# The next layer's first modulation, made one chunk per scan in place of six ahead of the scans

**Profiler page.** How to read it: one execution, slowest core, us unless ns; L and a number is a source line. 1 busy time by engine, 2 the same in 40 slices (tenths; PEclk the granted TensorE clock), 3 DMA queues, 4 the chain that set the end, 5 groups by cost and what they waited for, 6 DMA issues and landing times.

```text
span 2683.5 us, 48355 instructions
## 1 busy us (share of the span) xinstructions
PE 2254.8 (84%) x19922; PEld 1679.7 (63%) x19922; DVE 1162.3 (43%) x1905; ACT 694.2 (26%) x1216; POOL 351.1 (13%) x389
## 2 busy tenths in 40 slices
PE   3999668887998879999549994888889987999993
PEld 1895457776787745555239852777767876555551
DVE  1457725544533622222353674455543336222224
ACT  1223423431212312222123242343222223122120
POOL 0000012120000032322100000222200002232220
PEclk9898869988999899999859986799889998999996
DMA  6333330000323379999632342100002342889886
GB/s 262 118 117 145 118 119 3 6 2 2 118 89 146 141 306 351 333 350 354 248 133 99 122 186 107 60 7 2 2 25 94 141 174 108 333 337 354 324 336 254
DMA packets 69265, 437.81 MB, mean 163 GB/s; under 512 B 23856, under 2 KB 26800, under 8 KB 37424
## 3 DMA queue, kind: packets, MB, share of 16 engines
q1 hardware_dynamic: 37504, 381.88, 36.8%
q0 software_dynamic: 28800, 37.83, 4.3%
q10 hardware_dynamic: 2736, 14.94, 1.3%
HBM read 545.96 MB, written 57.93 MB: 225 GB/s over the span
## 4 chain that ended last, share of the span: by engine, by line
PE 63%; DMA 15%; DVE 14%; issue 4%; ACT 3%; POOL 1%; SPq 0%; ACTq 0%; DVEq 0%; POOLq 0%
PE ps L1380 45%; DMA y_rows<-arena,mat 10%; PE ps L1956 8%; PE ps L1979 5%; DMA slot<-weights 2%; PE ps L1943 2%; DMA arena<-y_rows 1%; DMA h_room<-weights 1%; DVE W_lo L430 1%; DVE arena L1096 1%; DVE arena L1182 1%; DMA branches<-weights 1%; DVE arena L1080 1%; DVE arena L1336 1%; DVE arena L1001 1%
## 5 line engine op out<-in xcount | busy, mean ns | idle before, releaser
L1380 PE MATMUL ps<-arena 64*64 64x64 f32 (+5 forms) x8704 | 479.3, 249 | 92.9 <-POOL arena L531 20.4
L1380 PEld LDWEIGHTS ps<-arena 64*64 64x64 f32 (+3 forms) x8704 | 410.5, 152 | 155.5 <-issue 52.8
L1380 PE MATMUL ps<-H_hi,W_lo 128*128 128x384 f32 x768 | 270.9, 353 | 35.3 <-DVE H_lo L900 28.8
L1956 PE MATMUL ps<-arena 128*64 128x256 f32 x1408 | 268.1, 389 | 19.3 <-ACT arena L817 17.0
L1380 PE MATMUL ps<-H_lo,W_hi 128*128 128x384 f32 x768 | 264.0, 344 | 0.0
L1380 PE MATMUL ps<-H_hi,W_hi 128*128 128x384 f32 x768 | 263.9, 344 | 0.0
L424 ACT ACTIVATE W_hi<-slot 128x3072 fp32r<-128x3072 f32 x44 | 121.8, 2769 | 388.9 <-DMA slot<-weights 172.5
L531 POOL TENSOR_TENSOR arena<-arena,con 128x256 f32<-128x256 f32 x144 | 108.8, 756 | 838.4 <-ACT arena L721 577.3
L1956 PEld LDWEIGHTS ps<-arena 128*64 128x64 f32 x1408 | 155.3, 139 | 97.4 <-ACT arena L817 19.3
L430 DVE TENSOR_TENSOR W_lo<-slot,W_hi 128x3072 fp32r<-128x3072 f32 x44 | 147.8, 3358 | 146.1 <-ACT W_hi L424 145.7
L1313 DVE COPY arena<-ps 128x512 f32<-128x512 f32 x100 | 69.2, 692 | 269.1 <-DMA y_rows<-arena,mat 209.8
(11 more groups left out here) (273 smaller groups left out, 3630.5 us busy)
## 6 DMA issues: line engine op xcount, KB each, us to landing
slot<-weights SPq DMA_DIRECT2D x130, 1536.0 KB, 6.7
arena<-weights SPq DMA_DIRECT2D x92, 1536.0 KB, 10.5
h_room<-weights ACTq DMA_DIRECT2D x48, 1536.0 KB
branches<-weights ACTq DMA_DIRECT2D x24, 1536.0 KB
arena<-y_rows SPq DMA_DIRECT2D x8, 1536.0 KB, 18.1
slot<-y_rows SPq DMA_DIRECT2D x4, 1536.0 KB, 8.1
mat<-params SPq DMA_DIRECT2D x3, 1664.0 KB, 16.2
h_room<-weights SPq DMA_DIRECT2D x2, 1536.0 KB, 25.8
```

Source lines behind the costliest of these rows:

```text
L1380: mm = eng.matmul(*args, **kw)
L1956: mm = eng.matmul(ps[o, 2 + i % 2, 0:256], XT[:, i % 2, k, o], w[h][0][:, k * 256:(k + 1) * 256], start=(k == 0), stop=(k == KD - 1))
```

**Timings so far.**

| what | value |
|---|---|
| median of 3 runs | 2676.57 us (2674.57 to 2688.27) |
| the profiled execution | 2685.56 us |
| its span, first to last instruction | 2683.5 us |
| PE busy | 2254.8 us (84%) |
| DVE busy | 1162.3 us (43%) |
| ACT busy | 694.2 us (26%) |
| POOL busy | 351.1 us (13%) |
| mean granted clock of PE | 0.904 |

**Computes.**

```python
def trunk_layer(x, cvec, P, l, ctx=None, rope=None):
    mod = jnp.dot(jax.nn.silu(cvec), P['mod_w'][l]) + P['mod_b'][l]      # (6 * 1024) columns
    sh1, sc1, gt1, sh2, sc2, gt2 = jnp.split(mod[:, None, :], 6, axis=-1)
    h = rms_norm(x, P['norm1_g'][l]) * (1 + sc1) + sh1
    z = jnp.dot(h, P['w_in'][l])
    ...                                            # attention, gating
    for d in range(2):                             # RWKV: a recurrence over time
        ...
        s_fin, o_d = wkv_scan(s_init[d], r_h, heads(w_d), k_d, v_h, kk, heads(a_d), reverse=(d == 1))
    ...
    x = x + gt1 * jnp.dot(merged, P['w_out'][l])
    h2 = rms_norm(x, P['norm2_g'][l]) * (1 + sc2) + sh2
    return x + gt2 * moe(h2, P, l), ...
```

**Patch.** The loop of six chunks leaves its place ahead of the scans. Scan n (0 to 5) makes chunk `MOD_B + n`: `mod_chunk` at level 2 into bank 5, between `pair_grams(n, 0)` and `level_x(n, 2, 0)`, and `mod_turn` at level 3 into six columns of bank 7, behind `pair_grams(n, 2)`. ACT copies the row behind its two Y copies of level 2. DVE copies the six columns to their place in `next_mod` behind `mask_grams(n, 2)` (`keep_next`). New waits on PE keep the banks apart: for the next scan's decays (`decay_ready`) ahead of the chunk, for its rates (`rate_ready`) ahead of the turn (in the last scan both are replaced or left out), and for `modb_ready` ahead of `residue(n)` and, in the last scan, ahead of `bonus_and_gate(0)`. The semaphore `mod_row_filled` is gone; the last product of a chunk, here and in the attention, raises `slot_taken` instead, which both frees the slot and tells ACT that the row is made.

```diff
@@ scalar
                 def mod_rows(c, bank):
-                    eng.wait_ge(mod_row_filled, c + 1)
+                    eng.wait_ge(slot_taken[(C_MODB + c) % SLOTS], (C_MODB + c) // SLOTS + 1)
                     do(eng.activation(mod_row[:, c % 2, :], ps[:, bank, 0:3 * P], ACT.Copy), mod_row_ready)
...
-                for c in range(MOD_B, MOD_B + MOD_A):
-                    mod_rows(c, 6 + c % 2)
...
+                        if lv == 2:
+                            mod_rows(MOD_B + n, 5)
@@ vector
-                eng.wait_ge(modb_filled, MOD_B + 1)
-                do(eng.tensor_copy(next_mod[:, :, :], ps[:, 5, 0:6 * MOD_A].rearrange("p (m g) -> p m g", g=2)), modb_ready)
+                def keep_next(n):
+
+                    eng.wait_ge(modb_filled, MOD_B + n + 1)
+                    do(eng.tensor_copy(next_mod[:, 3 * n:3 * n + 3, :], ps[:, 7, NEXT_AT:NEXT_AT + 6].rearrange("p (m g) -> p m g", g=2)),
+                       modb_ready)
+
...
                     mask_grams(n, 2)
+                    keep_next(n)
                     invert(n, 3, 0)
@@ tensor
                     if k1 == KD:
-                        mm.then_inc(mod_row_filled, 1)
+                        mm.then_inc(slot_taken[(C_MODB + c) % SLOTS], 1)
...
-                        if m == 0:
-                            mm.then_inc(slot_taken[(C_MODB + c) % SLOTS], 1)
...
-                for c in range(MOD_B, MOD_B + MOD_A):
-                    mod_chunk(c, 6 + c % 2)
-                    if c > MOD_B:
-                        mod_turn(c - 1, 5, 6 * (c - 1 - MOD_B))
-                mod_turn(MOD_B + MOD_A - 1, 5, 6 * (MOD_A - 1)).then_inc(modb_filled, 1)
...
                     eng.wait_ge(gram_ready, 8 * n + 8)
+                    eng.wait_ge(modb_ready, MOD_B + n + 1)
...
                     if j:
                         eng.wait_ge(bonus_done, 2 * j)
                         eng.wait_ge(outgate_ready, j)
+                    else:
+                        eng.wait_ge(modb_ready, MOD_B + MOD_A)
...
                         if n:
                             eng.wait_ge(r_ready, 2 * n)
-                        else:
-                            eng.wait_ge(modb_ready, MOD_B + 1)
                         decay_or_rate(n + 1, 0)
...
                     pair_grams(n, 0)
+                    if more:
+                        eng.wait_ge(decay_ready, 4 * n + 8)
+                    else:
+                        eng.wait_ge(r_ready, 2 * n)
+                    mod_chunk(MOD_B + n, 5)
                     level_x(n, 2, 0)
...
                     pair_grams(n, 2)
+                    if more:
+                        eng.wait_ge(rate_ready, 4 * n + 8)
+                    mod_turn(MOD_B + n, 7, NEXT_AT).then_inc(modb_filled, 1)
                     if not more:
                         bonus_and_gate(0)
```

More of the change, by code:

```diff
@@ L107 @@
     (17 + 3 * i, 18 + 3 * i, 19 + 3 * i) for i in range(4)] + [(29, 30)]
+NEXT_AT = 448
 SCANS = [(0, 0), (1, 0), (0, 1), (1, 2), (0, 2), (1, 1)]
@@ L324, in program @@
         hi_ready, parts_used = lsem("hi_ready"), lsem("parts_used")
-        mod_row_filled, mod_row_ready, modb_filled, modb_ready = (
-            lsem(n) for n in ("mod_row_filled", "mod_row_ready", "modb_filled", "modb_ready"))
+        mod_row_ready, modb_filled, modb_ready = (lsem(n) for n in ("mod_row_ready", "modb_filled", "modb_ready"))
         par_landed = lsem("par_landed")
```

**Predicted.** The prediction saw the wait chain mostly on TensorE, with slot loads and an ACT wait delaying the scans: 70.5 us gained less 30 us paid in scans gives 40.5, so 2636 us against the 2676.57 median; range 2620 to 2658.

**Effect.** New time over old: 0.985, so faster.

| | before | after |
|---|---|---|
| median | 2679.86 us (4 runs, 2674.57 to 2688.27) | 2640.17 us (4 runs, 2638.22 to 2643.55) |
| ratio | 1 | 0.985 (95%: 0.982 to 0.988) |
| profiled execution | 2685.56 us | 2638.22 us |
| span | 2683.5 us | 2636.2 us |
| PE busy | 2254.8 us | 2242.6 us |

The change gains 39.7 us, and the forecast was a gain of 40.5. The median lies 4 us above the forecast of 2636 and inside its range. Most of these 4 us come from the base: the forecast set out from a median of 2676.57 us (three runs), and with a fourth run that median is 2679.86.

A forecast was written before the change was run, and what follows sets the result against it.

The forecast's parts named there:

- Part 1: Ahead of the scans: without the block, first products wait only for the queries; 35.96 and 34.52 us gained, 70.5 in all.
- The clock at the start: Start of the scans: half clock before and after the change; counted as nothing, bound 5 us per layer either way.
- Part 2: Slot loads in scans and attention: over 30 us to spare in scans, no attention wait on a slot; cost zero.
- Part 3 and 4: Scans, levels 2 and 3: unhidden chunk 1.2, 0.7 or 2.1 us by scan; unhidden turn 0.5 us; 7.3 and 2.5 per layer.
- Part 5: Last scan: PE waits for keep_next, idle 3.4 us; inversion 4.15 us late, plus 1.0 us for the clock, per layer.
- The gaps hide it all: Rival, scans: gaps cover chunks and turns, only the last scan's 4.15 us stay; 2614 us, chance 0.08.
- Everything is paid at half clock: Rival, scans: every chunk and turn costs its half-clock length, 59 us in all; gain 11.5, 2665 us, chance 0.09.
- the clock falls: Rival, scans: new chunks and waits break PE's bursts and lower its clock; slower, 2710 us at 0.75, chance 0.03.
- The load isn't hidden: Rival, scans: slots come back too late, four waits of 6 us stand in the scans, 48 us; 2684 us, chance 0.02.

The follow-up runs named there:

- e8: Kernel after, plus 16 useless TensorE products in the wait ahead of the first scan; 2645.20 us, 0.987 of the kernel before.
- e9: Kernel after, plus 26 useless TensorE products in the wait ahead of the first scan; 2640.87 us, 0.986 of the kernel before.
- e7: Kernel after, but four chunks ahead of the scans again, the other two in gaps of scans 3 and 4; 2603.17 us, 0.972 of before.
- e2: Kernel after, but the slot is given back by the turn's first product as before the change; 2644.46 us, 0.987 of the kernel before.
- e1: Kernel before with its block of six chunks kept, only the slot given back by a chunk's last product; 2638.14 us against 2678.67.
- e4: Kernel after without the chunks' products, turns, row copies and keep_next in the scans, slots still loaded; 2607.65 us, 0.973 of the kernel before.
- e3: Kernel after, with the last scan's keep_next moved amid DVE's bonus products; 2636.92 us in six runs, 0.984 of the kernel before.
- e5: Kernel after, each chunk moved ahead of the first pair products, its turn ahead of level 3's second Y products; 2615.10 us, 0.975 of before.

**Why the prediction was right.**

**Part 1, the block removed.** Forecast 35.96 and 34.52 us; the two traces give 35.9 and 34.5. The step that mattered was to ask what else the first products wait for: the queries, which stood in the trace of before as a row that nobody waited for.

**The clock at the start.** Counted at nothing, and the scans began at 0.52 and 0.53. I had written that the scans start at half clock before the change too. For layer 1 that holds, but in layer 2 the first 48 instructions took 1.16 us, which is full clock, and now they take 1.98. That costs 0.8 us there, inside the bound of 5. What PE does just ahead decides, as e8 and e9 show: with 7.3 us of idle the scans began at 0.50, with 0.84 us at 1.00. Idle time right ahead isn't needed for it: in e7 products at half clock stand there without a gap, behind a wait of 4.50 us, and the scans begin at half clock as well (1.99 us).

**Part 2, the loads.** No load ends a wait of PE in the scans, and e2 shows that even the old hand-back has cover enough. But that the earlier hand-back does nothing was only half of its story. I had priced it inside the change alone, where it is indeed worth nothing; by itself it brings 40 us (e1), and I hadn't seen that the change holds two cures for one wait.

**Part 3 and 4, chunk and turn.** 1.40 and 0.76 us were forecast, 1.43 and 0.76 measured, and the part not hidden in scan 2 was 0.80 and 0.65 instead of 0.7 and 0.5. In scan 0 of layer 1 the chunk made level 2 1.32 us late (1.63, of which 0.31 stood there at level 1 already) and the turn level 3 another 0.75, instead of 1.2 and 0.5. In scan 1 the turn ran at half clock in part, and level 3 came 1.7 us later in both layers, where 0.5 was forecast. For the chunks of scans 3 and 4 I had taken the middle between full and half clock, 2.1 us each; in fact those of scan 3 ran at full and those of scan 4 at half clock.

The sum over a layer's scans, last scan with it, was forecast as 15 us; e4 gives 14.0 and 14.3 us for the stage and 32.5 us for the whole. The sum was better than its terms. Forecast were 1.7, 1.7, 1.2, 2.6, 2.6 and 5.15 us for the six scans. Against e4 they are 1.6, 3.0, 1.1, 0.2, 3.6 and 4.4 us longer in layer 1, and 1.6, -0.1, -0.3, 4.6, 3.3 and 5.1 in layer 2. The scans that miss most are those with another time at half clock than in e4: in layer 1 it is 3.4 us more in scans 1 and 4 and 3.4 less in scan 3; in layer 2 it is 3.4 less in scans 1 and 2, 6.9 more in scan 3 and 3.4 more in scan 4 and in the last. With 0.37 us taken off for each, the first five are 1.1 to 2.3 us in layer 1 and 1.0 to 2.0 in layer 2, and the last 4.4 and 3.8. So the mechanism holds. That the clock's part came out near what I had put into scans 3 and 4, and the sum within 1 us per layer, is in part luck.

**Part 5, the last scan.** Forecast: PE idle for 3.4 us, DVE's inversion 4.15 us late and 1.0 us for the clock. In layer 2 the wait was 3.31 us, and the inversions of levels 2 and 3 came 1.33 and another 4.36 us late, 5.7 in all; the half clock behind the wait made the gate 1.34 us longer. The term for the clock, 1.0 us, was 0.3 to 0.5 us too small. The Trainium skill's page "TensorE: Matmul & The Clock Gate" (section "HAM oscillation — how this bites in real kernels") tells of bursts that start slow after a wait. Here the gate behind the 3.31 us wait and the scans behind 17.6 us of idle did so, and e3 with a wait of 1.22 us ran at full clock.

**The rivals.** "The gaps hide it all" (2614 us) is out by the result, but e5 and e7 show that it was a question of place: 0.2 to 0.8 us was right for the places that the change chose, and gaps of 1.14 and 1.30 us were in the same traces. "Everything is paid at half clock" and "the clock falls" are out, with 0.92 and 0.90 over the scans and ten of twelve chunks at full clock. "The load isn't hidden" is out by e2.

**The sum.** In the two profiles the gain is 47 us of span: 69.5 up to the first mask, less 22.8 for the scans, and 0.5 in the rest. The medians give 40. The difference lies in the two profiled executions: that of before stood 5.7 us above the median of its four runs, with 27 us more at half clock in its scans than e1's, and that of after 2.0 us below its own. So what the chunks cost in the scans depends on what they are set against: 22.8 us against the profiled execution of before, 28.3 against e4, 32.9 against e1, for a forecast of 30. That 40.5 and 39.7 lie so close is, with such a spread, luck too.

**What to carry to other kernels.**

When a wait is to be removed, look first at what gives the resource back and when: one semaphore moved from the turn to the chunk brought as much as six chunks moved into the scans. Work that goes into a busy stage costs by its place, so list the gaps of the stage with their releasers and put it where the engine waits for another engine anyway; the same twelve chunks cost 28 us of the scans behind the pair products and some 8 us in the gaps around them, where the clock was higher too (24 and 10 us if both are set at e4's clock, by the estimate from e1). And work that fits beside a long instruction of another engine (here 9.8 us of reciprocal) is best left there.

**What the runs showed of the hardware.**

The granted clock of TensorE was 0.50 to 0.53 at the start of the scans after 7.3 and 17.6 us of idle and 1.00 after 0.84 us. Behind a wait of 3.31 us in the last scan it was 0.50 in both layers, and behind one of 1.22 us (e3) 1.00.

Some 5 us saved in the first two scans of a layer by a warm start didn't show in the time of the kernel.

Executions of the same code differ mostly by the time at half clock, at 0.37 us for each microsecond of it. The attention is the plainest case. From its first reduction to the reciprocal it took either 90.1 to 91.5 us, with 22 to 23 us at half clock, or 93.0 to 93.3 us, with 28. Both occur in kernels with the later and the earlier hand-back, and in the two layers of one execution. So a stage can be 3 us longer or shorter by its stretch at half clock alone.
